# Encoder layer on Trainium2: the low part of each weight chunk written over its raw copy, deeper rings, and the short convolution summed in one bank

## The chip, the cores and the metric

The kernel runs on one Trainium2 chip, on 8 cores at once. The metric is the device time of the slowest core in microseconds (us). Every core streams the same weights and computes on its own piece of the sequence.

## What is computed

One layer of a streaming encoder: a half-step feed-forward block (FFN1), token mixing, a second feed-forward block (FFN2) and a gated per-layer input, each with a norm before and after. Width is 1024, the hidden width 2816, all numbers are float32.

```python
r = x + 0.5 * rms_norm(swiglu_ffn(rms_norm(x, norm_ffn1_pre), w_ffn1_gate_up, w_ffn1_down), norm_ffn1_post)
z = rms_norm(r, norm_mix_pre) @ w_in                     # q | k | v | b | c | xv
attn_out = attend(q, k, v)                               # 8 heads, own chunk + 2 before, sink in the denominator
conv_out, conv_state = gated_short_conv(b, c, xv, conv_prev, conv_w)
mixed = concatenate([rms_norm(attn_out), rms_norm(conv_out)]) @ w_out
r = r + rms_norm(mixed, norm_mix_post)
r = r + 0.5 * rms_norm(swiglu_ffn(rms_norm(r, norm_ffn2_pre), ...), norm_ffn2_post)
gate = sigmoid(rms_norm(r, norm_ple_pre) @ w_ple_gate)
r = r + rms_norm(gate * (p @ w_ple_proj), norm_ple_post)

def gated_short_conv(b_gate, c_gate, xv, conv_prev, conv_w):
    cin = c_gate * xv
    padded = concatenate([conv_prev, cin])
    conv = padded[0:t] * conv_w[0] + padded[1:t+1] * conv_w[1] + padded[2:t+2] * conv_w[2]
    return b_gate * conv, padded[-2:]
```

## The kernel before

**Chunks.** The weights come as 84 chunks of 1 MB (128 x 2048 float32), each used once: 0 to 21 the up projection of FFN1, 22 to 32 its down projection, 33 keys and values, 34 and 35 q, 36 and 37 c, 38 and 39 x, 40 and 41 b, 42 to 45 (`OUT`) the output projection, 46 to 78 (`FFN2`), 79 (`PROJ`), 80 to 83 (`GATE`). In FFN2 the steps run a0, b0, a1, b1, a2, d0, b2 and so on: a and b are the up projection of one pair of hidden blocks, d is its down projection, two pairs later.

**Split products.** Every product is taken as three, of high and low parts. So each chunk passes four stations: the queue SP loads it into a slot of the ring `raw`; ScalarE (ACT) copies it, rounded, into a slot of `whi` (`split`, L376, or in halves, `split_half`, L384); VectorE (DVE) subtracts, raw less high, into a slot of `wlo` (`split`, L663; halves L673); TensorE (PE) multiplies (L1072 to L1074; in the up stage L1088 and L1092). There are 6 raw slots, from chunk 51 on 9 (the three more are called `grown`), 4 high and 4 low slots. A load waits until the low part of its slot's last chunk is made (L305). The high copy runs 4 chunks ahead of PE and the low one 3.

**Order.** Each engine works through a list written out by hand. Where a split stands in that list is fixed, and an engine that waits lets nothing behind pass. In the up stage DVE, for each hidden block, forms the last block's product, takes up the gate and up sums out of the banks (`gate`, `up`, L706, L707, which free them for PE) and makes one low part (chunks 3 and 4 together in one step, L712).

**Mixing.** PE makes scores and c, x and b; DVE takes maxima pair by pair (`soften`, L837 to L842), ACT the exponentials (`exps`, L518). Then ACT loads the table of the roots (`load_roots`, L398) and copies transposed probabilities to `pT_turned` (L540), which PE needs for `turn_probs` 4 to 7, whose banks these copies free, and for `weigh` (L1238), the product with v. For the convolution DVE forms `cin` (c times x, L852), PE shifts it by one and by two rows (L1256, two banks), DVE multiplies each shifted copy by its tap (L888, L891), and GpSimd (POOL) forms the third tap (L358) and adds (L361, L364). `mixed` normalizes, PE transposes (`turn_mixed`), and chunk 42 follows.

**Norms.** After chunk 45 and after chunk 79 stands a norm over whole rows: `gain_rows` (L920), reciprocal, `r` (L943), transposes on PE (L1044), `xs` high on ACT (L601) and low on DVE (L950), and then the next chunk with each piece of `xs`. Half splits stand between these steps.

**FFN2.** DVE forms `h2` (L1007), PE transposes it, ACT makes the high part of `hs2` and DVE its low part (`hidden2_low`, L990), which the d steps need.

## Time and profile before

| | |
|---|---|
| time, median of 3 runs | 354.79 us (354.14 to 355.93) |
| the profiled execution's own time | 355.74 us |
| its span on core 0, the slowest | 353.8 us (other cores 350.8 to 352.6) |
| busy: PE, DVE, ACT, POOL | 335.2, 286.7, 245.8, 38.0 us |
| share of the span: PE, DVE, ACT, POOL | 95%, 81%, 69%, 11% |
| chain that ended last, by engine | PE 68%, DMA 11%, DVE 10%, ACT 6% |
| HBM | 92.34 MB read, 264 GB/s over the span |
| clock granted to PE, mean of core 0 | 0.992 of full speed |

PE is busy nearly throughout, so what can be won lies in its few idle stretches. The busy share of the others says how near an engine is to taking PE's place. The chain is followed back from the last instruction; where it names a transfer, that was the last thing for which some instruction waited, even if it waited for very little.

### The profile page before, as it was taken

The numbers are of one execution on the slowest core, as the hardware profiler recorded it, in microseconds if no ns is written. First come the engines' busy times: TensorE is split into PE (matmuls) and PEld (weight loads), VectorE is DVE, ScalarE is ACT, GpSimd is POOL, SyncE is SP. The second block draws the span as 40 slices with busy tenths as digits, with TensorE's granted clock in tenths as the row PEclk, the third lists the DMA queues.
The fourth block names the chain that finished last, engine by engine and source line by source line (L and its number), as shares of the span: only waits on it lengthen the run. The fifth ranks groups of instructions, "written<-read, shape, count | busy, mean of one in ns | idle before, by whom it ended". The sixth has DMA issues, their size and how long they took to land.

```text
span 353.8 us, 5041 instructions; the slowest of 8 cores (350.8 to 353.8 us)
## 1 busy us (share of the span) xinstructions
PE 335.2 (95%) x1958; PEld 282.8 (80%) x1958; DVE 286.7 (81%) x362; ACT 245.8 (69%) x337; POOL 38.0 (11%) x59
## 2 busy tenths in 40 slices
PE   8698999999999999999999998989999999998992
PEld 8597999999999999999986665655676676765672
DVE  1478999988888887358768976988999888888785
ACT  4765876666655584565588887759877777777873
POOL 0332222222222100000000030000000000000000
PEclk9999999999999999999999998999999999999998
DMA  6999999966577678985609993699999999999501
GB/s 108 344 302 343 329 326 320 350 237 225 206 233 239 227 251 267 283 317 205 237 0 268 339 359 117 215 295 332 335 338 344 335 343 347 342 346 320 212 0 44
DMA packets 15275, 93.58 MB, mean 264 GB/s; under 512 B 1936, under 2 KB 3282, under 8 KB 4436
## 3 DMA queue, kind: packets, MB, share of 16 engines
q1 hardware_dynamic: 15024, 91.88, 78.4%
q10 hardware_dynamic: 228, 1.38, 1.5%
q8 instruction: 15, 0.25, 0.3%
q14 instruction: 8, 0.07, 0.1%
HBM read 92.34 MB, written 0.92 MB: 264 GB/s over the span
## 4 chain that ended last, share of the span: by engine, by line
PE 68%; DMA 11%; DVE 10%; ACT 6%; issue 2%; SPq 2%; POOLq 0%; DVEq 0%; ACTq 0%
PE bank L1088 15%; PE bank L1072 9%; PE bank L1092 9%; PE bank L1138 9%; PE bank L1073 9%; PE bank L1074 9%; DMA grown<-w 6%; PE bank L1146 5%; DMA raw<-w 5%; DVE wlo L663 4%; ACT whi L376 3%; PE bank L1044 2%; DVE wlo L673 1%; SPq L311 1%; DVE r L943 1%
## 5 line engine op out<-in xcount | busy, mean ns | idle before, releaser
L663 DVE TENSOR_TENSOR wlo<-raw,whi 128x2048 fp32r<-128x2048 f32 x67 | 160.6, 2403 | 7.3 <-ACT whi L376 7.0
L376 ACT ACTIVATE whi<-raw 128x2048 fp32r<-128x2048 f32 x68 | 129.6, 1911 | 20.6 <-PE bank L1146 9.4
L1072 PE MATMUL bank<-whi,xs 128*96 128x512 f32 (+1 forms) x184 | 70.7, 384 | 2.3 <-DVE xs L881 1.2
L1088 PE MATMUL bank<-xs,whi 128*128 128x384 f32 x352 | 66.8, 341 | 4.4 <-ACT whi L414 1.9
L1073 PE MATMUL bank<-whi,xs 128*96 128x512 f32 (+1 forms) x184 | 68.4, 372 | 0.0
L1074 PE MATMUL bank<-wlo,xs 128*96 128x512 f32 (+1 forms) x184 | 68.2, 371 | 0.0
L1088 PEld LDWEIGHTS bank<-xs,whi 128*128 128x128 f32 x352 | 60.9, 188 | 5.4 <-ACT whi L414 2.2
L1092 PE MATMUL bank<-xs,wlo 128*128 128x192 f32 x352 | 42.8, 274 | 0.2 <-DVE wlo L663 0.2
L1092 PEld LDWEIGHTS bank<-xs,wlo 128*128 128x128 f32 x352 | 42.5, 191 | 0.5 <-DVE wlo L663 0.5
L1072 PEld LDWEIGHTS bank<-whi,xs 128*96 128x96 f32 x184 | 30.0, 163 | 14.6 <-issue 2.7
L1074 PEld LDWEIGHTS bank<-wlo,xs 128*96 128x96 f32 x184 | 29.9, 162 | 10.2
L1073 PEld LDWEIGHTS bank<-whi,xs 128*96 128x96 f32 x184 | 30.0, 163 | 8.0
L1138 PE MATMUL bank<-hs,whi 128*128 128x384 f32 x176 | 34.3, 339 | 0.0
L1138 PEld LDWEIGHTS bank<-hs,whi 128*128 128x128 f32 x176 | 29.9, 188 | 0.3 <-DVE hs L701 0.3
L663 DVE TENSOR_TENSOR wlo<-grown,whi 128x2048 fp32r<-128x2048 f32 x12 | 27.4, 2286 | 0.6 <-ACT whi L376 0.2
L425 ACT ACTIVATE half_b<-bank 128x384 f32<-128x384 f32 x22 | 10.7, 486 | 23.7 <-PE bank L1092 23.5
L376 ACT ACTIVATE whi<-grown 128x2048 fp32r<-128x2048 f32 x12 | 22.9, 1916 | 4.4 <-PE bank L1074 2.8
L352 POOL TENSOR_TENSOR gate<-gate,rstd 128x192 f32<-128x192 f32 x22 | 15.2, 691 | 73.4 <-DVE gate L706 66.8
L1146 PE MATMUL bank<-hs,wlo 128*128 128x192 f32 x176 | 22.8, 276 | 0.0
L1146 PEld LDWEIGHTS bank<-hs,wlo 128*128 128x128 f32 x176 | 21.7, 191 | 0.0
L1072 PE MATMUL bank<-whi,hs 128*96 128x512 f32 x44 | 17.4, 395 | 0.0
L1073 PE MATMUL bank<-whi,hs 128*96 128x512 f32 x44 | 17.3, 394 | 0.0
(162 smaller groups left out, 349.5 us busy)
## 6 DMA issues: line engine op xcount, KB each, us to landing
raw<-w SPq DMA_DIRECT2D x71, 1024.0 KB, 12.0
grown<-w SPq DMA_DIRECT2D x12, 1024.0 KB, 17.3
g_nat_sb<-g_nat ACTq DMA_DIRECT2D x1, 1152.0 KB, 12.6
raw<-w SPq DMA_DIRECT2D x2, 512.0 KB, 8.9
xT_sb<-xT SPq DMA_DIRECT2D x2, 384.0 KB, 7.1
x_nat_sb<-x_nat SPq DMA_DIRECT2D x1, 768.0 KB, 13.2
...
```

The source lines that it names most:

```text
L352: nc.gpsimd.tensor_tensor(gate1[:, f % 2], gate1[:, f % 2], rstd[:, 1], ALU.mult).then_inc(gate_scaled, 1)
L376: nc.scalar.activation(whi[:, c % SPLIT], raw_of(c), ACT.Copy).then_inc(hi_made, 1)
L425: nc.scalar.activation(half_b[:, f % 2], bank[:, f % 2 * 2:f % 2 * 2 + 2, N1:2 * N1], ACT.Copy)\
L663: nc.vector.tensor_tensor(wlo[:, c % SPLIT], raw_of(c), whi[:, c % SPLIT].bitcast(F32), ALU.subtract).then_inc(lo_made, 1)
L1044: return nc.tensor.transpose(dst, src, ident[0:n, 0:n])
L1072: nc.tensor.matmul(dst, x_hi, hi(c, at, n), start=start, stop=False)
L1073: nc.tensor.matmul(dst, x_lo, hi(c, at, n), start=False, stop=False)
L1074: return nc.tensor.matmul(dst, x_hi, lo(c, at, n), start=False, stop=stop)
L1088: nc.tensor.matmul(bank[:, f % 2 * 2 + part, 0:2 * N1], hi(f, (part * KD + k) * P, P), xs[:, k].rearrange("p a t -> p (a t)"), start=(k == ...
L1092: return nc.tensor.matmul(bank[:, f % 2 * 2 + part, 0:N1], lo(f, (part * KD + k) * P, P), xs[:, k, 0], start=False, stop=(k == KD - 1))
L1138: nc.tensor.matmul(bank[:, 4 + m % 2, 0:2 * N1], hi(c, at + i * P, P), hs[:, k + i].rearrange("p a t -> p (a t)"), start=(k + i == 0), sto ...
L1146: mm = nc.tensor.matmul(bank[:, 4 + m % 2, 0:N1], lo(c, at + i * P, P), hs[:, k + i, 0], start=False, stop=(k + i == KF - 1))
```

## The change

The low part of a chunk is written into the slot that holds its raw copy (`lows` and `raw` lie at one place). The ring has 8 slots, and from chunk 50 on 11. There are 6 slots for high parts. ACT makes the high part 6 chunks ahead and DVE the low part 5 ahead, except in the up stage (4 and 3 as before) and in the first steps of the down stage, where a table builds the lead up. A load now waits until PE has used its slot's last chunk. In the convolution DVE multiplies `cin` by two taps (98 x 512 each) ahead of the shift, PE adds both shifted products in one bank between chunks 40 and 41, POOL keeps one multiplication, and DVE adds its result. The store of `cin` and the high copy of chunk 45 stand ahead of ACT's copies of the probabilities. No DVE half split stands inside the two norms.

```diff
-RAW, SPLIT = 6, 4
-GROWN, MORE = FFN2 - 1, 3
...
+RAW, SPLIT = 8, 6
+LONG_RING = OUT + 8
+LONG_SLOTS = (8, 9, 2, 10, 3, 4, 5, 6, 7, 0, 1)
+MORE = len(LONG_SLOTS) - RAW
 WARM_UPS = 24
-HI_AHEAD, LO_AHEAD = 4, 3
+UP_HI_AHEAD, UP_LO_AHEAD = 4, 3
+DOWN_HI = {0: (4,), 1: (5,), 2: (6, 7), 3: (8,), 4: (9, 10)}
+DOWN_LO = {0: (3,), 1: (4,), 2: (5, 6), 3: (7,), 4: (8, 9)}
+HI_AHEAD, LO_AHEAD = 6, 5
...
-        wlo = sb("wlo", [P, SPLIT, W], F32R)
...
+            s = raw_slot(c)
+            return lows[:, s] if s < RAW else (low0, low1, low2)[s - RAW][:]
...
                     if before(c):
-                        sync.wait_ge(lo_made, before(c)[-1] + 1)
-                    if c == GROWN + RAW:
+                        sync.wait_ge(chunk_used, before(c)[-1] + 1)
+                    if c == LONG_RING:
                         sync.wait_ge(chunk_used, MIX + 9)
-                    if c == GROWN + RAW + 1:
+                    if c == LONG_RING + 1:
+                        sync.wait_ge(pv_done, 2)
+                        sync.wait_ge(conv_made, 1)
+                        sync.wait_ge(stored, 16)
+                    if c == LONG_RING + 3:
                         sync.wait_ge(m_scaled, 2)
...
-                nc.gpsimd.tensor_tensor(t_b[:], cin[0:NB], conv_w[:, 2], ALU.mult).then_inc(last_tap, 1)
-                pool.wait_ge(last_tap, 1)
-                pool.wait_ge(conv_step, 1)
...
-                pool.wait_ge(conv_step, 2)
-                nc.gpsimd.tensor_tensor(t_a[:], t_a[:], t_b[:], ALU.add).then_inc(conv_step, 2)
+                nc.gpsimd.tensor_tensor(t_b[:], cin[0:NB], conv_w[0:NB, 2], ALU.mult).then_inc(last_tap, 1)
...
-                split(OUT)
+                split(OUT + 2)
                 exps(3)
...
-                for at in ACT_TURNS:
+                act.wait_ge(cin_made, 1)
+                act.dma_start(cin_d, cin[0:NB]).then_inc(stored, 16)
+                split(OUT + 3)
...
-                act.dma_start(cin_d, cin[0:NB]).then_inc(stored, 16)
+                for at in ACT_TURNS[:3]:
+                    turned_copy(at)
                 for i, (n, b) in enumerate(MIXED):
                     if i:
-                        split_half(OUT + 2, 1)
-                        split(OUT + 3)
+                        split_half(FFN2, 1)
+                        split(FFN2 + 1)
                     act.wait_ge(conv_made if n else attn_made, 1)
...
+                    if i == 0:
+                        for at in ACT_TURNS[3:]:
+                            turned_copy(at)
+                        split_half(FFN2, 0)
...
+                split(FFN2 + 2)
+                split(FFN2 + 3)
...
-                post_norm(0, FFN2 - 1, FFN2 + 2)
-                operand(0, G_PRE2, {KD - 1: (FFN2 - 1 + HI_AHEAD,)})
...
+                        split(FFN2 + 5)
                         split(c - 1 + HI_AHEAD)
                     if FFN2 < c < PROJ - 2:
...
-                split_half(GATE + 1, 0)
-                post_norm(1, PROJ - 1, GATE + 1)
-                operand(1, G_PLE, {2: (GATE + 2,), KD - 1: (GATE + 3,)})
...
-                    nc.vector.tensor_tensor(wlo[:, c % SPLIT], raw_of(c), whi[:, c % SPLIT].bitcast(F32),
+                    nc.vector.tensor_tensor(low_of(c), raw_of(c), whi[:, c % SPLIT].bitcast(F32),
...
-                    for c in {0: (2,), 1: (3, 4)}.get(f, (f + LO_AHEAD,)):
+                    for c in {0: (2,), 1: (3,), 2: (4, 5)}.get(f, (f + UP_LO_AHEAD,)):
...
-                for c in (MIX + 5, MIX + 6, MIX + 7):
+                for c in (MIX + 7, MIX + 8, OUT):
                     split(c)
                 for pair in range(3):
...
-                split(MIX + 8)
...
+                dve.wait_ge(cin_made, 1)
+                dve.wait_ge(conv_cache_in, 16)
+                nc.vector.tensor_tensor(c_sb[:], cin[:], conv_w[:, 1], ALU.mult).then_inc(conv_step, 1)
+                nc.vector.tensor_tensor(t_a[:], cin[:], conv_w[:, 0], ALU.mult).then_inc(conv_step, 1)
+                split(OUT + 1)
                 soften(3)
-                split(OUT)
+                dve.wait_ge(shifted, 1)
+                dve.wait_ge(last_tap, 1)
+                nc.vector.tensor_tensor(t_b[:], bank[0:NB, SHIFT_BANK], t_b[:], ALU.add).then_inc(conv_step, 1)
...
+                dve.wait_ge(conv_step, 3)
+                dve.wait_ge(chunk_used, MIX + 9)
+                nc.vector.scalar_tensor_tensor(m_nat[:, 1], bank[0:NB, B_BANK], col(R_INV), t_b[:], ALU.mult, ALU.mult).then_inc(conv_made, 1)
...
-                        split_half(GATE + 1, 1)
...
-                split_half(FFN2 + 1, 1)
...
-                split(FFN2 + 2)
+                split_half(FFN2 + 3, 0)
...
-                split(FFN2 + LO_AHEAD)
+                split_half(FFN2 + 3, 1)
...
                         if j == 0:
-                            split(c + LO_AHEAD)
+                            for ahead in (FFN2 + 4, FFN2 + 5, c + LO_AHEAD):
+                                split(ahead)
...
-                split_half(GATE + 1, 0)
...
-                split(GATE + 2)
...
+                def shift_rows():
+                    pe.wait_ge(conv_step, 2)
+                    nc.tensor.matmul(bank[0:NB, SHIFT_BANK], shift[:, 0], c_sb[:], start=True, stop=False)
+                    nc.tensor.matmul(bank[0:NB, SHIFT_BANK], shift[:, 1], t_a[:], start=False, stop=True).then_inc(shifted, 1)
...
                 pe.wait_ge(scaled, 4)
-                columns(MIX + 7, B_BANK)
+                columns(MIX + 7, B_BANK, shift_rows)
...
-                for n, b in enumerate(SHIFT_BANKS):
-                    nc.tensor.matmul(bank[0:NB, b], shift[:, n], cin[:], start=True, stop=True).then_inc(shifted, 1)
+                pe.wait_ge(conv_step, 3)
+                turn_probs(4)
+                turn_probs(5)
                 pe.wait_ge(p_act, 1)
...
                 pe.wait_ge(p_dve, 1)
...
                 weigh(0)
+                pe.wait_ge(p_dve, 3)
+                turn_mixed(0)
                 pe.wait_ge(p_act, 5)
...
-                turn_mixed(0)
```

DVE in the mixing stage, from the maximum of pair 2 to that of pair 3. `nm` and `se` close a pair, `s_sb,mx<-bank,mask_sb` opens the next one. Before:

```order
L840 SCALAR_TENSOR_TENSOR nm<-mx,nsinks 96x2
L842 TENSOR_TENSOR se<-sinks_sb,nm 96x2
L663 TENSOR_TENSOR wlo<-raw,whi 128x2048
L852 SCALAR_TENSOR_TENSOR cin_sb<-bank,stat,c_sb 96x512
L837 ISA s_sb,mx<-bank,mask_sb 96x320
L837 ISA mx 96x1
L837 ISA s_sb,mx<-bank,mask_sb 96x320
L837 ISA mx 96x1
L840 SCALAR_TENSOR_TENSOR nm<-mx,nsinks 96x2
L842 TENSOR_TENSOR se<-sinks_sb,nm 96x2
L663 TENSOR_TENSOR wlo<-raw,whi 128x2048
```

The same stretch of the changed kernel:

```order
L852 SCALAR_TENSOR_TENSOR nm<-mx,nsinks 96x2
L854 TENSOR_TENSOR se<-sinks_sb,nm 96x2
L863 SCALAR_TENSOR_TENSOR cin_sb<-bank,stat,c_sb 96x512
L866 TENSOR_TENSOR c_sb<-cin_sb,conv_w_sb 98x512
L867 TENSOR_TENSOR t_a<-cin_sb,conv_w_sb 98x512
L677 TENSOR_TENSOR lows<-raw,whi 128x2048
L849 ISA s_sb,mx<-bank,mask_sb 96x320
L849 ISA mx 96x1
L849 ISA s_sb,mx<-bank,mask_sb 96x320
L849 ISA mx 96x1
L852 SCALAR_TENSOR_TENSOR nm<-mx,nsinks 96x2
L854 TENSOR_TENSOR se<-sinks_sb,nm 96x2
```

The low part (128x2048) of one chunk stood ahead of `cin` and one behind pair 3; now two products of `cin` and one low part stand between `cin` and pair 3.

ACT in the mixing stage, from the exponentials of the last pair (`s_sb,rs`) to the copies of transposed probabilities. Before:

```order
L518 ACTIVATE s_sb,rs<-s_sb,nm 96x320 x2
L534 ACTIVATE es<-se 96x8
L398 ACT_TABLE_LOAD
L398 ACTIVATE warm<-eps 128x1
L540 ACTIVATE pT_turned<-bank 128x288 x3
L376 ACTIVATE whi<-raw 128x2048
L540 ACTIVATE pT_turned<-bank 128x288 x2
```

The same stretch of the changed kernel:

```order
L525 ACTIVATE s_sb,rs<-s_sb,nm 96x320 x2
L541 ACTIVATE es<-se 96x8
L404 ACT_TABLE_LOAD
L404 ACTIVATE warm<-eps 128x1
L546 DMA cin<-cin_sb 96x512
L382 ACTIVATE whi<-raw 128x2048
L552 ACTIVATE pT_turned<-bank 128x288 x3
L562 ACTIVATE junk,stat<-m_nat 96x512
L564 ACTIVATE stat<-stat,eps 96x1
L552 ACTIVATE pT_turned<-bank 128x288 x2
```

A store and a whole high copy (of chunk 45) now stand between the table load and the first copy into `pT_turned`; the copy of a whole chunk that stood behind the third is gone.

DVE at the start of FFN2, from the first `h` (`h2` of pair 0) to the first `hs` (`hidden2_low(0)`, which chunk 51 needs). Before:

```order
L663 TENSOR_TENSOR wlo<-raw,whi 128x2048
L1007 SCALAR_TENSOR_TENSOR h<-bank,stat,sg 96x256
L663 TENSOR_TENSOR wlo<-raw,whi 128x2048
L663 TENSOR_TENSOR wlo<-grown,whi 128x2048
L990 TENSOR_TENSOR hs<-bank,hs 128x2x96
L663 TENSOR_TENSOR wlo<-grown,whi 128x2048
```

The same stretch of the changed kernel (`low` is a slot of the longer ring):

```order
L684 TENSOR_TENSOR lows<-raw,whi 128x1024
L1018 SCALAR_TENSOR_TENSOR h<-bank,stat,sg 96x256
L677 TENSOR_TENSOR low<-grown,whi 128x2048 x2
L677 TENSOR_TENSOR lows<-raw,whi 128x2048
L677 TENSOR_TENSOR low<-grown,whi 128x2048
L1001 TENSOR_TENSOR hs<-bank,hs 128x2x96
L677 TENSOR_TENSOR lows<-raw,whi 128x2048
```

Two whole low parts stood between `h` and `hs`, now four.

## Rows read from the trace of the kernel before

**Rows 1.** Waits of the queue SP, core 0: us in total, times, longest
```profile
SPq L311 <- DVE wlo L663: 244.6, 71, 14.1
```

**Rows 2.** Core 0 by stretches: us, busy by engine, PEclk, DMA share, GB/s
```profile
214.00:220.00 6.00, 5.06 (x20) 3.57 (x19) 3.18 (x7) 4.10 (x7) 0.00 (x0) 0.72 0.22 57
...
250.00:320.00 70.00, 70.00 (x314) 48.88 (x313) 63.95 (x44) 53.22 (x43) 0.00 (x0) 1.00 1.00 342
```

**Rows 3.** The same view of core 2
```profile
8.00:18.00 10.00, 7.51 (x41) 7.32 (x40) 5.23 (x7) 6.83 (x10) 3.09 (x4) 0.83 1.03 351
214.00:220.00 6.00, 6.00 (x32) 4.32 (x31) 5.10 (x8) 4.02 (x7) 0.00 (x0) 1.00 0.47 175
```

**Rows 4.** Groups by line, core 0, 234 to 320 us: busy us, mean ns
```profile
L663 DVE TENSOR_TENSOR wlo<-raw,whi 128x2048 fp32r<-128x2048 f32 x21 | 47.9, 2285 | 2.2 <-ACT whi L376 2.0
```

**Rows 5.** Timeline of ACT, core 0: start us, us, what [idle before]
```profile
320.82 1.93 ACT L376 ACTIVATE whi<-grown 128x2048 fp32r<-128x2048 f32 x1 [0.83 <-DMA grown<-w]
```

**Rows 6.** Timeline of PE in the up stage, core 0
```profile
34.37 3.09 PE L1088 MATMUL bank<-xs,whi 128*128 128x384 f32 x16 [0.97 <-DVE up L707]
```

**Rows 7.** Timeline of DVE in the up stage, core 0
```profile
28.62 4.89 DVE L663 TENSOR_TENSOR wlo<-raw,whi 128x2048 fp32r<-128x2048 f32 x2
...
39.65 2.68 DVE L663 TENSOR_TENSOR wlo<-raw,whi 128x2048 fp32r<-128x2048 f32 x1
```

**Rows 8.** Timeline of POOL, up stage, core 0
```profile
39.47 0.71 POOL L354 TENSOR_TENSOR up<-up,rstd 128x192 f32<-128x192 f32 x1
```

**Rows 9.** Timeline of POOL, mixing stage, core 0
```profile
202.99 1.29 POOL L358 TENSOR_TENSOR t_b<-cin_sb,conv_w_sb 96x512 f32<-96x512 f32 x1 [82.99 <-DVE cin_sb L852]
```

**Rows 10.** Timeline of DVE, mixing stage, core 0
```profile
199.58 2.28 DVE L663 TENSOR_TENSOR wlo<-raw,whi 128x2048 fp32r<-128x2048 f32 x1
201.78 0.74 DVE L852 SCALAR_TENSOR_TENSOR cin_sb<-bank,stat,c_sb 96x512 f32<-96x512 f32 x1
...
203.38 0.92 DVE L840 SCALAR_TENSOR_TENSOR nm<-mx,nsinks 96x2 f32<-96x2 f32 x1
```

**Rows 11.** Timeline of ACT, mixing stage, core 0
```profile
204.33 0.56 ACT L518 ACTIVATE s_sb<-s_sb,nm 96x320 f32<-96x320 f32 x1 [1.82 <-DVE nm L840]
...
207.06 0.99 ACT L540 ACTIVATE pT_turned<-bank 128x288 f32<-128x288 f32 x3
207.93 1.92 ACT L376 ACTIVATE whi<-raw 128x2048 fp32r<-128x2048 f32 x1
```

**Rows 12.** Timeline of PE, end of the mixing stage, core 0
```profile
209.08 4.07 PE L1238 MATMUL bank<-pT_turned,v_sb 96*128 96x384 f32 x12
...
215.22 0.67 PE L1072 MATMUL bank<-whi,xs 128*96 128x512 f32 x1 [0.94 <-DVE xs L881]
```

**Rows 13.** Timeline of PE, that norm and the first chunks of FFN2, core 0
```profile
232.57 0.30 PE L1044 MATMUL bank<-ident_sb,r 96*128 96x96 f32 x1 [1.18 <-DVE r L943]
...
233.75 0.44 PE L1072 MATMUL bank<-whi,xs 128*96 128x512 f32 x1 [0.27 <-DVE xs L950]
...
246.76 0.47 PE L1072 MATMUL bank<-whi,xs 128*96 128x512 f32 x1
...
249.61 0.39 PE L1072 MATMUL bank<-whi,hs 128*96 128x512 f32 x1
```

**Rows 14.** Timeline of DVE, start of FFN2, core 0
```profile
243.01 0.47 DVE L1007 SCALAR_TENSOR_TENSOR h<-bank,stat,sg 96x256 f32<-96x256 f32 x1
...
248.83 0.35 DVE L990 TENSOR_TENSOR hs<-bank,hs 128x192 fp32r<-128x192 f32 x1
```

**Rows 15.** Timeline of DVE in the last norm, core 0
```profile
337.04 1.22 DVE L673 TENSOR_TENSOR wlo<-raw,whi 128x1024 fp32r<-128x1024 f32 x1
```

**Rows 16.** Timeline of ACT in the last norm, core 0
```profile
334.23 1.91 ACT L376 ACTIVATE whi<-raw 128x2048 fp32r<-128x2048 f32 x1
```

**Rows 17.** Timeline of PE in the last norm, core 0
```profile
334.35 0.39 PE L1072 MATMUL bank<-whi,xs 128*96 128x512 f32 x1
...
338.63 0.45 PE L1072 MATMUL bank<-whi,xs 128*96 128x512 f32 x1 [0.38 <-DVE xs L950]
```

More of the change, by code:

```diff
@@ L461, in _ @@
                     if c < MIX - 1:
-                        split(c + HI_AHEAD)
+                        for ahead in DOWN_HI.get(c - DOWN1, (c - DOWN1 + HI_AHEAD,)):
+                            split(DOWN1 + ahead)
                     if c < DOWN1 + 2:
@@ L526, in _ @@
                 act.wait_ge(pre_inverted, 1)
-                nc.scalar.activation(c_sb[:], bank[0:NB, C_BANK], ACT.Copy, scale=col(R_INV)).then_inc(c_made, 1)
+                nc.scalar.activation(c_sb[0:NB], bank[0:NB, C_BANK], ACT.Copy, scale=col(R_INV)).then_inc(c_made, 1)
                 split(MIX + 4 + HI_AHEAD)
@@ L556, in _ @@
                                          scale=1.0 / DA).then_inc(m_rooted, 1)
+                    if i == 0:
+                        for at in ACT_TURNS[3:]:
+                            turned_copy(at)
+                        split_half(FFN2, 0)
+                    for k in range(4):
+                        kk = 4 * n + k
+                        act.wait_ge(m_turned, 2 * i + k // 2 + 1)
+                        nc.scalar.activation(xs2[:, kk, 0], bank[:, b[k // 2], k % 2 * NB:(k % 2 + 1) * NB], ACT.Copy,
+                                             scale=gT[:, G_ATTN + kk:G_ATTN + kk + 1]).then_inc(op_hi_made, 1)
                     for g in range(2 if i == 0 else 0):
@@ L561, in _ @@
                             .then_inc(o_made, 1)
-                    for k in range(4):
-                        kk = 4 * n + k
-                        act.wait_ge(m_turned, 2 * i + k // 2 + 1)
-                        nc.scalar.activation(xs2[:, kk, 0], bank[:, b[k // 2], k % 2 * NB:(k % 2 + 1) * NB], ACT.Copy,
-                                             scale=gT[:, G_ATTN + kk:G_ATTN + kk + 1]).then_inc(op_hi_made, 1)
-                split(FFN2)
-                split(FFN2 + 1)
+                split(FFN2 + 2)
+                split(FFN2 + 3)
                 def square_piece(s, i):
@@ L593, in post_norm @@
                     root_rows(s)
-                    split_half(ahead, 1)
+                    if s == 0:
+                        split_half(ahead, 1)
                 def operand(s, gain, after):
@@ L775, in _ @@
                     if c < MIX - 1:
-                        split(c + LO_AHEAD)
+                        for ahead in DOWN_LO.get(c - DOWN1, (c - DOWN1 + LO_AHEAD,)):
+                            split(DOWN1 + ahead)
                     for m in range(KD - 1):
```

88 lines of the change are left out of this document (35 added, 53 removed).

## The prediction

> **What bounds the kernel now.** I read the page first, for the shares; then the stretches of core 0 and of a second core, for PE and its clock; then the waits of the loading queue; and last the timelines around every place where PE stood idle.
>
> From 250 to 320 us PE is busy for all of the 70.00 us, while DVE has 63.95 and ACT 53.22 [rows 2]. There PE's own work is the bound: 2.85 us from chunk 50 to chunk 51 [rows 13]. A low part costs DVE 2.285 us [rows 4]. So the change can win nothing within FFN2 by being further ahead; only PE's idle stretches are to be had.
>
> The loading queue waits 244.6 us in all for low parts [rows 1], and the chain names a load of about 20 us near the end. That looks as if the ring were too short. But the high copy that waited for this load started at 320.82, after 0.83 us idle [rows 5], and PE had no idle time there. The queue's wait is the wait of a side with time to spare. Four more slots' worth of lead is cover, and I cost it at nothing. What hides it is PE's own 2.85 us a chunk; if that cover were gone, its price is the 0.83 us of rows 5, once.
>
> The clock is the second thing. Core 0 holds 0.72 of full speed from 214 to 220 us [rows 2], so part of it ran at 1.2 instead of 2.4 GHz; PE had just stood idle for 0.94 us [rows 12]. Half speed for 3.4 of the 6 us gives this mean, and costs about 1.6 us. Core 2 is at 1.00 there and had its fall between 8 and 18 us [rows 3]. The time is that of the slowest core, and such a fall is in core 0's; for the forecast I hold their number equal.
>
> **The change part by part** (after less before, in us, against the profiled execution's own 355.74 us, 0.95 above the median of 354.79).
>
> *Up stage.* PE waited 0.97 us at chunk 4 for DVE's `up` [rows 6], which stood behind two low parts of 4.89 us [rows 7]. Now one stands there, so the wait goes. The second low part moves behind the next `up`, which then comes late by some 0.3: **-0.7** (bounds -0.9 and -0.2).
>
> *Mixing, DVE.* Before, a low part ran from 199.58, `cin` from 201.78 for 0.74, and pair 3 was done when `nm` ended at 204.30 [rows 10]. Now `cin` starts at 199.6 and ends at 200.4. Two products of 98x512 follow, at 0.7 each by the row of `cin`, of the same length, and a low part of 2.2. POOL's product `t_b` lies beside them. It takes 1.29 us [rows 9]. What it does to DVE stands in `nm`: this tiny instruction took 0.92 us and ended at 204.30, where POOL ended at 204.28 [rows 9, 10]. In the up stage a low part of 2.68 us began at 39.65, while POOL worked until 40.18 [rows 7, 8]: 0.4 more than the 2.285 of rows 4. So a DVE instruction that reads two tiles in SBUF stands still while POOL works. I take the whole 1.29 (bounds 0 and 1.29): 200.4 + 1.4 + 1.3 + 2.2 gives 205.3 for the start of pair 3, and 1.1 for its two maxima and `nm`: 206.4 instead of 204.3. That is 2.1 later.
>
> The Trainium skill, "SBUF — State Buffer", section "SBUF: two separate sides", says that DVE with two SBUF inputs and GpSimd share a port pair as an exclusive lock, and the loser blocks fully. The trace agrees, by the 0.92 us above. Without that rule and those rows pair 3 would be 0.9 late, not 2.1, and the sum 1.2 less.
>
> *Mixing, ACT.* The exponentials of pair 3 waited for `nm` [rows 11]. Its copies into `pT_turned` began at 207.06, so they move to 209.1. Ahead of them now stand the store's issue and a high copy of 1.92 [rows 11]: first copies at 211.1, 4 later. The copy of 1.92 that lay behind them is gone, which gives a part back. Behind ACT stands PE: `turn_probs` 6 and 7 and `weigh` need these banks. The shift products, 1.9 us, now lie between chunks 40 and 41, so PE comes to `turn_probs` 6 at 208.7 to 209.2 and stands idle for 2 to 3 us. The third copy ends at 212.1; `weigh(0)` takes 2.0, the transposes of the convolution 0.5, `weigh(1)` 2.0 (half of 4.07 each [rows 12]), with 0.5 between them: chunk 42 starts at 217.2 instead of 215.22 [rows 12]: **+2.0** (bounds +0.7, POOL costing nothing, and +2.5). POOL's two additions and the convolution's way through PE and back are gone, but they lay on the old path, and the new one goes through pair 3.
>
> *Norm before FFN2.* A half split on DVE, 1.22 us long by its like in rows 15, stood between the two `gain_rows`; PE waited 1.18 for `r` [rows 13]. It is gone: **-1.0** (bounds -1.2 and -0.8), since ACT's statistics come in time for all but 0.2.
>
> *Start of FFN2.* Call S the start of chunk 46, 233.75 before; PE reached chunk 51 at 249.61, S + 15.9 [rows 13]. Five chunks of 2.85 are 14.25; the other 1.6 are transposes and small waits for low parts and `h`. The waits go, since the parts are made ahead and no high copy of ACT stands before its `sg`; I put PE's arrival at S + 14.8, an estimate between the two. Before, `h` ended at 243.48, S + 9.7, and `hs` two low parts later, at 249.18 [rows 14]. Now `h` ends at S + 7.7, a high copy of 1.9 earlier, and four low parts of 2.2 and `hs` follow: S + 16.8. PE waits 2 us there: **+0.9** (bounds -1.1, no wait at all, and +1.4). Behind it all is ahead again.
>
> *Last norm and gate.* ACT's high copy of 1.91 at 334.23 stood among the `xs` [rows 16], and a DVE half split of 1.22 too [rows 15]. Chunk 80 took from 334.35 to 338.63, 4.28 with two transposes, where 2.85 is its work [rows 13, 17]. Both are gone, and one more half split ahead of `r`: **-1.4** (bounds -1.6 and -0.9).
>
> *The rest.* DVE, ACT and PE do as many splits and products as before; the shift in one bank saves no matmul. Loads wait for PE instead of DVE, which is later, but on a longer ring.
>
> Sum: -0.7 + 2.0 - 1.0 + 0.9 - 1.4 = -0.2. That gives 355.5 against the execution's own time, and **354.6** at the median.
>
> **The rivals.**
> *A. A further fall of the clock.* PE stands idle for 2 to 3 us ahead of `turn_probs` 6 and for 2 at chunk 51. For: the fall on core 0 came after a shorter wait [rows 2, 12]. Against: core 2 went through the same place at full clock [rows 3]. One more on the slowest core is 1.6: 356.2.
> *B. POOL doesn't hold DVE up*, since DVE's products come first. Then -1.2: 353.4. Against it speak rows 9 and 10.
> *C. The clock falls less often in the slowest core*: -1.6, 353.0. For: core 2, whose fall lies near the start, had the shortest span.
> *D. The other side, well slower: the low part in place costs DVE more.* DVE now reads and writes one slot, which no row shows. Three FFN2 chunks are 3 low parts and 0.8 of `h` and `hs` [rows 14] against 8.55 of PE. It decides from 2.6 us a low part. The nearest dearer row is 2.68 [rows 7]: 0.3 us in each of 11 rounds, 3.3 in all, 358. Against: the same bytes are read and written.
> *E. The lead pays*, because loads on some core come late in a way that core 0 doesn't show, or the start of FFN2 does not wait: 2 to 3 less, 351.8.
>
> **How the numbers follow.** Forecast 0.42, A 0.19, B 0.13, C 0.09, D 0.08, E 0.09. A difference of 0.5%, 1.8 us, is about what a measurement of this kernel can tell from none: faster is under 353.0, slower over 356.6. Faster: E, half of C, a third of B and a tail of the forecast, 0.26. Slower: D, a third of A and a tail of the forecast for bounds that add up, 0.19. Same: 0.55. The forecast's own bounds, taken together as few go one way at once, give 353.0 to 356.0. The range reaches to A and E: 351.8 to 356.9, which leaves out D and the outer part of E.
>
> **What would show it.** The wait of 0.97 at chunk 4 is gone. `t_a` or `c_sb` on DVE shows over 1 us instead of 0.7. Exponentials of pair 3 start near 206.4, the first `pT_turned` copy near 211, chunk 42 near 217. No wait of 1 us stands in the norm; PE waits about 2 us at chunk 51 for `hs`; chunk 80 takes about 3 us. DVE's low part stays at 2.28 us. I am wrong if loads were the bound after all (PE denser in FFN2 than its 2.85), if the low part in place is dearer, or if PE's new waits bring the clock down on every core.

## The result, and the profile after

The changed kernel takes 356.64 us (median), the kernel before 354.94 us over the same sessions. The ratio of the two, each session compared with its own runs of the kernel before, is 1.0036, 95% interval 1.0024 to 1.0048. So the change makes the kernel a little slower; the forecast was 354.6 against 354.79, no change. The profiled execution was the quickest of its kernel, 354.35 us. All ratios leave out the executions in which a whole die ran at a lower clock, which happens with every kernel.

The page of the changed kernel, core 6: busy time, share and count by engine; the chain; two groups by line.

```profile
span 352.6 us, 5033 instructions; the slowest of 8 cores (348.6 to 352.6 us)
PE 334.1 (95%) x1958; PEld 282.7 (80%) x1958; DVE 288.1 (82%) x362; ACT 245.0 (69%) x336; POOL 35.5 (10%) x57
...
PE 77%; DVE 9%; ACT 7%; DMA 3%; issue 2%; POOL 1%; SPq 1%; DVEq 0%; ACTq 0%
...
L677 DVE TENSOR_TENSOR lows<-raw,whi 128x2048 fp32r<-128x2048 f32 x70 | 168.0, 2404 | 7.1 <-ACT whi L382 6.6
...
L677 DVE TENSOR_TENSOR low<-grown,whi 128x2048 fp32r<-128x2048 f32 x10 | 22.7, 2284 | 1.7 <-ACT whi L382 1.5
```

The page hardly differs: a low part written over its raw copy costs what it cost, 2284 ns in the long ring against 2285 [rows 4]. (The 2404 ns of `lows` are a mean over the whole kernel, in which this group had 2403 before.) What differs shows only by stage and by core. Each length below runs from the first PE instruction of one stage to the first of the next, worked out from the timelines of all 8 cores:

| stage on PE, us | before | after |
|---|---|---|
| chunks 0 to 5 | 31.6 to 33.5, mean 32.1 | 30.5 to 31.8, mean 31.0 |
| scores to `weigh(0)` | 17.63 | 20.1 to 21.6, mean 20.6 |
| `weigh(0)` to chunk 42 | 6.14 | 4.40 on cores 4 and 7; 5.4 to 5.7 on the six others |
| chunk 42 to 46 | 16.95 (18.5 on cores 0, 5) | 15.97 |
| chunk 46 to 51 | 15.87 (17.43 on core 1) | 16.84 |
| chunk 51 to `PROJ` | 80.74 (81.2 on core 6) | 80.75 (82.2 on core 3) |
| `PROJ` to PE's end | 16.91 | 15.36 |

On cores 4 and 7 the new kernel is 348.6 and 349.3 us long, shorter than every core before (350.8 to 353.8). On the six others a stretch right behind PE's new wait ran at the lower clock; such a stretch is called a fall below. The windows of the changed kernel over that place, of cores 0, 1, 4 (the row behind core 0's is its window at chunk 51, and the last is core 3's there). Columns: stretch, us, busy time of PE, PEld, DVE, ACT, POOL with counts, PEclk, DMA share, GB/s.

```profile
207.00:217.00 10.00, 8.05 (x28) 4.93 (x29) 5.06 (x10) 7.46 (x17) 0.00 (x0) 0.83 1.00 325
246.00:254.00 8.00, 5.86 (x27) 4.18 (x28) 8.00 (x6) 5.89 (x5) 0.00 (x0) 1.00 0.98 307
...
207.00:217.00 10.00, 7.04 (x26) 4.12 (x25) 4.98 (x13) 7.53 (x17) 0.00 (x0) 0.83 0.97 332
...
207.00:217.00 10.00, 8.75 (x40) 5.71 (x41) 6.80 (x11) 8.77 (x19) 0.00 (x0) 1.00 1.00 320
...
246.00:254.00 8.00, 6.14 (x21) 4.26 (x22) 8.00 (x6) 4.98 (x3) 0.00 (x0) 0.79 0.92 303
```

The same window of the kernel before, core 4 (as five others) and core 5; core 0 has its fall there too [rows 2]:

```profile
207.00:217.00 10.00, 8.48 (x39) 5.03 (x38) 6.75 (x14) 8.70 (x18) 2.54 (x2) 1.00 0.52 192
...
207.00:217.00 10.00, 8.47 (x31) 5.30 (x30) 5.71 (x13) 7.65 (x15) 1.76 (x2) 0.83 0.40 138
```

Two cores of eight before, six of eight after. Now PE's timeline. Changed kernel, core 4, which kept its clock:

```profile
208.06 0.70 PE L1054 MATMUL bank<-ident_sb,s_sb 96*96 96x96 f32 x6 [2.49 <-ACT pT_turned L552]
208.75 2.18 PE L1253 MATMUL bank<-pT_turned,v_sb 96*128 96x384 f32 x6
211.12 0.52 PE L1054 MATMUL bank<-ident_sb,xn 96*128 96x96 f32 x4 [0.19 <-DVE xn L892]
211.48 2.13 PE L1253 MATMUL bank<-pT_turned,v_sb 96*128 96x384 f32 x6
213.15 0.69 PE L1082 MATMUL bank<-whi,xs 128*96 128x512 f32 x1
...
229.12 0.45 PE L1082 MATMUL bank<-whi,xs 128*96 128x512 f32 x1 [0.26 <-DVE xs L965]
...
245.97 0.45 PE L1082 MATMUL bank<-whi,hs 128*96 128x512 f32 x1 [2.15 <-DVE hs L1001]
```

The same kernel, core 0, which lost it:

```profile
208.95 0.70 PE L1054 MATMUL bank<-ident_sb,s_sb 96*96 96x96 f32 x6 [2.29 <-ACT pT_turned L552]
209.65 3.86 PE L1253 MATMUL bank<-pT_turned,v_sb 96*128 96x384 f32 x6
213.35 0.49 PE L1054 MATMUL bank<-ident_sb,xn 96*128 96x96 f32 x4
213.68 2.13 PE L1253 MATMUL bank<-pT_turned,v_sb 96*128 96x384 f32 x6
215.35 0.69 PE L1082 MATMUL bank<-whi,xs 128*96 128x512 f32 x1
```

Both waited the forecast 2 to 3 us for ACT's copies into `pT_turned`. Then the same six products took 2.18 us on one core and 3.86 on the other: 1.7 us, of which 0.4 comes back on the wait for `xn`. The waits at chunk 51 are 2.15 us too.

The forecast's row-level marks. DVE and POOL of the changed kernel, core 4, mixing:

```profile
196.84 0.69 DVE L866 TENSOR_TENSOR c_sb<-cin_sb,conv_w_sb 98x512 f32<-98x512 f32 x1
197.45 1.77 DVE L867 TENSOR_TENSOR t_a<-cin_sb,conv_w_sb 98x512 f32<-98x512 f32 x1
199.15 2.28 DVE L677 TENSOR_TENSOR lows<-raw,whi 128x2048 fp32r<-128x2048 f32 x1
...
202.28 0.16 DVE L852 SCALAR_TENSOR_TENSOR nm<-mx,nsinks 96x2 f32<-96x2 f32 x1
```
```profile
197.29 1.39 POOL L370 TENSOR_TENSOR t_b<-cin_sb,conv_w_sb 96x512 f32<-96x512 f32 x1 [80.41 <-DVE cin_sb L863]
```

`t_a` took 1.77 us beside POOL's product and `c_sb`, of the same length, 0.69 ahead of it. ACT of the same core:

```profile
194.78 1.92 ACT L382 ACTIVATE whi<-raw 128x2048 fp32r<-128x2048 f32 x1 [4.43 <-DMA raw<-w]
...
203.11 0.55 ACT L525 ACTIVATE s_sb<-s_sb,nm 96x320 f32<-96x320 f32 x1
...
205.82 1.90 ACT L382 ACTIVATE whi<-raw 128x2048 fp32r<-128x2048 f32 x1
207.62 0.99 ACT L552 ACTIVATE pT_turned<-bank 128x288 f32<-128x288 f32 x3
```

The first row was not in the forecast: ACT waits 4.43 us for the load of chunk 43, and everything behind it on ACT waits too. `nm` of pair 3 ended at 202.44, its exponentials began at 203.11. Before, ACT waited for no load between 180 and 212 us. The load itself did not come later than before: on core 0 it landed at 195.7 us, 198.8 before. ACT asks for it sooner, since the high copy runs 6 chunks ahead: before, it stood behind the first three copies into `pT_turned`, at 207.93 [rows 11], and now it stands ahead of all exponentials.

DVE at the start of FFN2, the same core; four low parts stand between `h` and `hs` (compare rows 14), as forecast:

```profile
236.27 0.48 DVE L1018 SCALAR_TENSOR_TENSOR h<-bank,stat,sg 96x256 f32<-96x256 f32 x1 [0.66 <-ACT sg L640]
236.67 4.48 DVE L677 TENSOR_TENSOR low<-grown,whi 128x2048 fp32r<-128x2048 f32 x2
241.07 2.28 DVE L677 TENSOR_TENSOR lows<-raw,whi 128x2048 fp32r<-128x2048 f32 x1
243.27 2.28 DVE L677 TENSOR_TENSOR low<-grown,whi 128x2048 fp32r<-128x2048 f32 x1
245.47 0.35 DVE L1001 TENSOR_TENSOR hs<-bank,hs 128x192 fp32r<-128x192 f32 x1
```

### The profile page after: what moved, and what is told of

Read it like the earlier page. It is cut to its first block, busy times and chain, and to the rows that moved or that the text cites. A ratio compares the mean times of both kernels' runs of the same rounds, so it can differ in the third digit from the quotient of the medians.

```text
span 352.6 us, 5033 instructions; the slowest of 8 cores (348.6 to 352.6 us)
## 1 busy us (share of the span) xinstructions
PE 334.1 (95%) x1958; PEld 282.7 (80%) x1958; DVE 288.1 (82%) x362; ACT 245.0 (69%) x336; POOL 35.5 (10%) x57
## 4 chain that ended last, share of the span: by engine, by line
PE 77%; DVE 9%; ACT 7%; DMA 3%; issue 2%; POOL 1%; SPq 1%; DVEq 0%; ACTq 0%
PE bank L1098 15%; PE bank L1082 12%; PE bank L1084 11%; PE bank L1083 11%; PE bank L1148 9%; PE bank L1102 9%; PE bank L1156 5%; DMA raw<-w 3%; ACT whi L382 3%; DVE lows L677 3%; PE bank L1054 2%; DVE low L677 2%; PE bank L1253 2%; ACT s_sb L525 1%; ACT L404 1%
## 5 line engine op out<-in xcount | busy, mean ns | idle before, releaser
L677 DVE TENSOR_TENSOR lows<-raw,whi 128x2048 fp32r<-128x2048 f32 x70 | 168.0, 2404 | 7.1 <-ACT whi L382 6.6
L382 ACT ACTIVATE whi<-raw 128x2048 fp32r<-128x2048 f32 x72 | 137.0, 1910 | 22.9 <-PE bank L1084 10.3
L1084 PE MATMUL bank<-lows,xs 128*96 128x512 f32 (+1 forms) x152 | 56.2, 370 | 0.0
L1102 PE MATMUL bank<-xs,lows 128*128 128x192 f32 x352 | 42.8, 274 | 0.0
L1102 PEld LDWEIGHTS bank<-xs,lows 128*128 128x128 f32 x352 | 42.5, 191 | 0.3 <-DVE lows L677 0.3
L1084 PEld LDWEIGHTS bank<-lows,xs 128*96 128x96 f32 x152 | 24.5, 161 | 8.5
L677 DVE TENSOR_TENSOR low<-grown,whi 128x2048 fp32r<-128x2048 f32 x10 | 22.7, 2284 | 1.7 <-ACT whi L382 1.5
L1156 PE MATMUL bank<-hs,lows 128*128 128x192 f32 x176 | 22.8, 276 | 0.0
L1156 PEld LDWEIGHTS bank<-hs,lows 128*128 128x128 f32 x176 | 21.7, 191 | 0.0
L382 ACT ACTIVATE whi<-grown 128x2048 fp32r<-128x2048 f32 x9 | 17.2, 1914 | 2.3 <-PE bank L1084 2.3
```

Of the source, the lines that this page charges most:

```text
L382: nc.scalar.activation(whi[:, c % SPLIT], raw_of(c), ACT.Copy).then_inc(hi_made, 1)
L677: nc.vector.tensor_tensor(low_of(c), raw_of(c), whi[:, c % SPLIT].bitcast(F32), ALU.subtract).then_inc(lo_made, 1)
L1084: return nc.tensor.matmul(dst, x_hi, lo(c, at, n), start=False, stop=stop)
L1102: return nc.tensor.matmul(bank[:, f % 2 * 2 + part, 0:N1], lo(f, (part * KD + k) * P, P), xs[:, k, 0], start=False, stop=(k == KD - 1))
L1156: mm = nc.tensor.matmul(bank[:, 4 + m % 2, 0:N1], lo(c, at + i * P, P), hs[:, k + i, 0], start=False, stop=(k + i == KF - 1))
```

## The experiments

The theory: without the clock's falls the change wins over 1 us, and PE's two new waits bring falls on nearly every core, of which the slowest decides the time. The rival: the waits themselves, or late loads, are the loss. Unless said otherwise each edit is made to the changed kernel, and a ratio is to the kernel before.

**The changed kernel again**, unedited, for a second profile.

> The changed kernel as it is, beside the next ones on the same chip. 356 us, ratio 1.001 to 1.005; half-clock records behind the wait ahead of turn_probs 6 on most cores.

Measured: 1.0059 (1.0036 to 1.0081). In this second profile seven cores of eight have a fall in mixing (`weigh(0)` to chunk 42 takes 5.4 to 7.3 us; 4.40 on core 5), three at chunk 51. A fall costs 1.0 to 2.9 us, by how long it lasts and how much work it meets: in the window 207 to 217 us the mean clock of the six cores that fell was 0.83 in the first profile, and in the second it was 0.66 on cores 0, 1 and 7.

**Keep PE busy in the two waits, and take neither wait away.** Idle products of no use run where PE would stand idle.

```diff
                 turn_probs(5)
+                pe.wait_ge(v_made, 2)
+                stay_warm(8, V_BANK)
                 pe.wait_ge(p_act, 1)
...
                     if kind == "d":
+                        if j == 0:
+                            stay_warm(8, 2)
                         pe.wait_ge(h2_lo_made, j + 1)
```

> The changed kernel with 8 idle-time matmuls (128x128, about 0.24 us each by the rows of the 9 that stand before the norm, 2.17 us) into a bank that is rewritten anyway, ahead of turn_probs 6 and ahead of chunk 51. No wait is taken away: PE computes nothing useful in them. Theory 'clock' (what the change wins is eaten because PE's new waits, 2.2 to 3.0 us and 2.15 us, bring the granted clock to half on more cores): no half-clock record behind these two places, slowest cores near 349 to 350 us instead of 352 to 355, time 352 to 353.5, ratio to the kernel before 0.992 to 0.996. Theory 'path' (the waits themselves cost the time, the clock falls as it did before): the same time as the changed kernel, 356, ratio 1.002 to 1.006.

Measured: 0.9947 (0.9929 to 0.9966). Core 0, the two windows, then PE's timeline (L1090 are the idle products):

```profile
207.00:217.00 10.00, 8.69 (x48) 5.95 (x47) 6.28 (x12) 8.74 (x19) 0.00 (x0) 1.00 1.01 325
246.00:254.00 8.00, 7.73 (x43) 5.76 (x42) 8.00 (x6) 5.81 (x5) 0.00 (x0) 1.00 0.97 316
```
```profile
206.96 1.98 PE L1090 MATMUL bank<-ones 128*128 128x128 f32 x16
210.06 0.70 PE L1054 MATMUL bank<-ident_sb,s_sb 96*96 96x96 f32 x6 [1.11 <-ACT pT_turned L552]
210.75 2.17 PE L1253 MATMUL bank<-pT_turned,v_sb 96*128 96x384 f32 x6
```

PE gets to its useful work no sooner: scores to `weigh(0)` takes 20.5 us on average, against 20.6. But all 8 cores show 1.00 in both windows, and the six products take 2.17 us. That alone is 0.9% against the changed kernel's ratio, 3.2 us, and turns slower into faster. It shows the theory: the clock's fall costs more than the rest of the change wins.

**Fill the first wait only.**

> e1 with the idle-time matmuls only ahead of turn_probs 6, not ahead of chunk 51. By the traces of the changed kernel (13 of 16 cores fell to half clock in mixing, 4 of 16 at chunk 51, each about 1.3 to 2.9 us) nearly all of e1's gain should come from the first place: 354 to 355, ratio 0.995 to 0.998.

Measured: 0.9972 (0.9956 to 0.9988). No fall in mixing, two of eight at chunk 51 (80.74 becomes 82.35 on cores 0 and 5). So the first wait brings 0.64 of the 0.9%. The 0.25 left for the second is less certain, as the intervals of the two builds overlap.

**The same filling in the kernel before**, two idle products ahead of `turn_mixed(0)` and four ahead of chunk 42.

> The kernel before with 2 idle-time matmuls (128x128) ahead of the transposes of the convolution and 4 ahead of chunk 42, where PE waits 0.58 and 0.94 us. Theory 'clock': the kernel before has its own falls there (2 of 8 cores in its trace), so the slowest core gets 1 us faster, ratio 0.994 to 0.999; the matmuls cost at most 0.2 us where they are longer than the wait. With the clock held in both, the change is then worth e1_fill over this one: 0.995 to 0.999. Theory 'path': ratio 1.000 to 1.001.

Measured: 1.0004 (0.9985 to 1.0024). Core 0, the old place and the next norm:

```profile
207.00:217.00 10.00, 9.84 (x54) 6.73 (x52) 6.98 (x14) 9.13 (x19) 2.54 (x2) 1.00 0.62 220
228.00:238.00 10.00, 8.35 (x41) 6.02 (x40) 6.70 (x19) 4.77 (x13) 0.00 (x0) 0.83 0.99 306
```

The ratio is outside the 0.994 to 0.999 that the theory gave and is the number of its rival; alone it doesn't speak for the theory. The trace says why nothing was won: the falls are gone at the old place, but cores 0, 1 and 3 have one at the norm, where PE stood idle for 1.16 us (core 1 alone before). So filling gains where the new waits are, and not here. That a fall removed comes up again at the next short wait is a reading of core 0; one profile doesn't show it.

**Shorten the first wait instead**: ACT makes the high part of chunk 45 behind all five copies into `pT_turned`, not ahead of them, and the first half of chunk 46's later too.

```diff
                 act.dma_start(cin_d, cin[0:NB]).then_inc(stored, 16)
-                split(OUT + 3)
...
-                for at in ACT_TURNS[:3]:
+                for at in ACT_TURNS:
                     turned_copy(at)
                 for i, (n, b) in enumerate(MIXED):
                     if i:
+                        split_half(FFN2, 0)
                         split_half(FFN2, 1)
...
                     if i == 0:
-                        for at in ACT_TURNS[3:]:
-                            turned_copy(at)
-                        split_half(FFN2, 0)
+                        split(OUT + 3)
```

> The changed kernel with ACT's high copy of chunk 45 moved behind its five copies of turned probabilities and behind the square and root of the convolution, and the half copy of chunk 46 behind the oT copies. PE's wait ahead of turn_probs 6 should fall from 2.3 to 0.4 us. Theory 'path': chunk 42 starts 1.0 us earlier on every core, ratio 1.000 to 1.002. Theory 'clock': besides, the fall behind this wait gets rarer (6 of 8 cores in the changed kernel's trace, 2 of 8 before), the chunk 51 wait stays: 354 to 355, ratio 0.996 to 1.000.

Measured: 0.9968 (0.9944 to 0.9991). PE of core 0:

```profile
208.71 0.70 PE L1052 MATMUL bank<-ident_sb,s_sb 96*96 96x96 f32 x6 [0.44 <-ACT pT_turned L551]
...
220.31 0.55 PE L1052 MATMUL bank<-ident_sb,xn 96*128 96x96 f32 x4 [0.76 <-DVE xn L890]
```

The wait is 0.4 to 1.2 us and no core falls there (core 4 has a fall at chunk 51). Scores to `weigh(0)` is 18.9 us on average, 1.7 less, but 1.0 of it comes back as a wait for the convolution's `xn`. Two routes to the same end, filling and shortening, give nearly the same time.

**Take away the second wait only**: `hs` of pair 0 moves ahead of the later high copy on ACT and ahead of two low parts on DVE, and `h` of pair 1 ahead of the next two. The DVE part:

```diff
-                            for ahead in (FFN2 + 4, FFN2 + 5, c + LO_AHEAD):
-                                split(ahead)
+                            split(FFN2 + 4)
+                            split(FFN2 + 5)
+                            hidden2_low(0)
+                            split(c + LO_AHEAD)
+                        if j == 1:
+                            split(c - 1 + LO_AHEAD)
+                            split(c + LO_AHEAD)
...
```

> The changed kernel with hs of pair 0 (ACT high part, DVE low part) made ahead of the parts of chunks 52 and 53, and h of pair 1 ahead of those of 53 and 54. PE's wait of 2.15 us at chunk 51 should go on every core. Both theories: chunk 51 starts 2 us earlier relative to chunk 46, ratio 0.996 to 0.999. 'Clock': no half-clock record near 248 us; the runs in which the slowest core is above 354 us get rare.

Measured: 0.9992 (0.9965 to 1.0019), just above what was expected. Chunk 46 to 51 falls from 16.84 to 14.52 us, 2.3 less, and 1.1 of it is paid back in FFN2 (81.8 instead of 80.75 at best). All 8 cores have a fall in mixing in this profile.

**Both moves.**

> Both moves together. If they add up: -1.0 in mixing, -2.1 at chunk 51 and fewer falls of the clock: 352 to 353.5, ratio 0.992 to 0.996, against 1.0036 of the changed kernel. If the waits only move (PE meets chunk 42 or the norm later), above 0.998.

Measured: 0.9931 (0.9901 to 0.9961), as expected. Two cores of eight still have a fall in mixing, the two that waited longest there, 1.51 us; another falls near 322 us, where PE had waited 2.17 us for `hs`.

**Take the late load off ACT's path**: the first build with filler, and ACT takes the exponentials of pairs 0 to 2 ahead of the high copy of chunk 43.

```diff
-                split(MIX + 4 + HI_AHEAD)
                 for pair in range(3):
                     exps(pair)
+                split(MIX + 4 + HI_AHEAD)
```

> e1_fill with ACT's exponentials of pairs 0 to 2 (and the table load ahead of them) put before its high copy of chunk 43. In the changed kernel ACT waits 3.6 to 4.6 us for the load of chunk 43, as the load had to wait until PE had used chunk 35 (before: until its low part was made). If that late load costs time on the path, the exponentials fill the wait, pair 3's exponentials start when its maxima are there (0.4 to 1.1 us earlier) and what is left of PE's wait falls from 1.0 to about 0.2: 0.7 us less than e1_fill, ratio 0.991 to 0.994. If the late load is hidden behind DVE's maxima, nothing: 0.9947.

Measured: 0.9907 (0.9883 to 0.9931). ACT's longest waits between 180 and 212 us, core 0: the changed kernel, then this one.

```profile
ACT whi L382 <- DMA raw<-w: 4.2, 1, 4.2
```
```profile
ACT s_sb L525 <- DVE nm L852: 3.6, 2, 1.9
```

The wait for the load is gone; scores to `weigh(0)` takes 19.8 to 19.9 us on six of eight cores and 20.0 on average, against 20.5 in the first build with filler. So ACT's wait for this load, costed at nothing, was a real term: 0.6 us of the stage. The ratio is 0.4% lower, 1.4 us, but the two intervals meet.

**Take POOL's product away**: with the filler, DVE forms the third tap behind pair 3.

> e1_fill with the third tap multiplied by DVE behind pair 3 instead of by POOL. If POOL's product blocks DVE, t_a goes from 1.78 us to 0.7 and pair 3 starts 1.1 us earlier; ACT's exponentials of pair 3 are held by ACT's own work until 0.1 to 0.7 us before, so the path gains 0.2 to 0.7 us at most, ratio 0.992 to 0.995. If not, DVE gets 0.7 us more work and the ratio is that of e1_fill, 0.9947, or a little above.

Measured: 0.9949 (0.9930 to 0.9968), as with filler alone. DVE and ACT of core 0:

```profile
199.72 0.68 DVE L865 TENSOR_TENSOR t_a<-cin_sb,conv_w_sb 98x512 f32<-98x512 f32 x1
```
```profile
197.77 1.92 ACT L380 ACTIVATE whi<-raw 128x2048 fp32r<-128x2048 f32 x1 [4.73 <-DMA raw<-w]
```

`t_a` is 0.68 us instead of 1.77: POOL did hold it up for 1.1 us. But pair 3's exponentials wait for ACT, which waits for its load, so nothing is won. (Core 0 had a fall in mixing here in spite of the filler, as the only one of eight.)

**The same with the exponentials moved.**

> e5 and e6 together: exponentials ahead of the late load, the third tap on DVE, idle-time matmuls in both waits. In e6 alone the 1.1 us that DVE won (t_a 0.68 instead of 1.79) was lost again, because ACT, late by the load, was not there. With ACT on time (e5: it waited 1.7 us for the maxima of pair 3) the 1.1 us should now reach PE, if nothing else holds it: but PE's 8 idle-time matmuls fill the wait of e5 already, so less than 1.1 can be seen, 0.3 to 0.9: 352.0 to 352.5, ratio 0.988 to 0.991. If the block of DVE never was on the path, 0.9907 as e5.

Measured: 0.9922 (0.9892 to 0.9953), above what was expected and the same as without the POOL edit (0.9907) within the intervals. Scores to `weigh(0)` is 19.67 to 20.07 us on seven cores; here the filler itself sets PE's length. POOL's 1.1 us could not be found in the time of any build.

**All moves.** First `hs`, exponentials and third tap with a filler in mixing alone; then those with the copies moved (and the high copy of chunk 47 a little later) and no filler; then the latter with four idle products.

> e9 with the earlier hs of e3 in place of the idle-time matmuls ahead of chunk 51. e3 alone showed the wait of 2.15 us gone but hardly a gain in time (0.9992 against 1.0036 and 1.0059 of the changed kernel), as the clock fell on all 8 cores in mixing. With the clock held there the 2.1 us should be seen in full: 350 to 350.5, ratio 0.982 to 0.986. If only the clock mattered: as e9.

> All four moves (copies ahead of the high copy of chunk 45, with the copy of chunk 47 now behind the square of the attention part, so that PE's wait of 0.76 us at chunk 44 in e2 goes; earlier hs; exponentials first; tap on DVE), and no idle-time matmul. If the waits are gone, no filler is needed: PE waits under 0.5 us ahead of turn_probs 6, chunk 42 starts 2 us earlier than in the changed kernel, half-clock records on at most 2 of 8 cores after 100 us: 349.5 to 351, ratio 0.980 to 0.986.

> e11 with 4 idle-time matmuls (1 us) ahead of turn_probs 6. If the clock still falls in e11 on some core in most runs, this is 0.5 to 1 us faster; if not, it is the same or up to 0.5 us slower, as the matmuls take PE's time where no wait is left.

Measured: 0.9894 (0.9865 to 0.9923), 0.9912 (0.9878 to 0.9945), 0.9919 (0.9889 to 0.9948). The first two miss what was expected by 0.3 and 0.5%. The first, 352.53 us, has the lowest ratio of the builds with all the work, but the intervals of the others overlap it. With four moves, scores to `weigh(0)` is 18.3 to 18.4 us on seven cores and one core of eight falls in mixing, so filler adds nothing. But chunk 51 to `PROJ`, 80.75 us in the changed kernel, is now 82.5 to 87.3, and 81.7 to 84.7 in the first of these builds. Four moves, core 1: ACT's wait from 250 to 325 us, and PE at 322:

```profile
ACT whi L380 <- DMA raw<-w: 8.9, 8, 1.7
```
```profile
322.39 0.44 PE L1088 MATMUL bank<-whi,hs 128*96 128x512 f32 x1 [3.39 <-DVE hs L1002]
```

In the changed kernel ACT waits for no load there. What was won ahead of FFN2 seems to be lost to the loads. A part of the loss is again the clock's: in each of the three profiles two cores have a fall near 322 us, where PE had waited 2.0 to 3.1 us (core 1 above waited 3.39 and kept its clock).

**Are they the bound?** The second and the first of these builds, and the exponentials' build as a control, with half of the load of six chunks of FFN2 left out. These kernels do not compute the layer: ACT copies the half that it has twice, so that all work but the loading keeps its size.

> e11 with the loads of six chunks of FFN2 (56, 58, 60, 62, 64, 66) cut to half; ACT copies the half it has twice and DVE subtracts the high copy from itself, so all other work keeps its size, and those chunks' products are not the reference's. e11 wins 2.3 us at chunk 51 and 2 in mixing, but its stretch from chunk 51 to PROJ took 82.5 to 87.3 us on the cores, 80.75 in the changed kernel, with ACT waiting for loads up to 2 us each. Theory 'loads' (PE has caught up with the loads there): 3 MB less is 9 us of loading, the stretch falls to 81.8 (80.75 and the 0.9 that pair 1's h costs), time 349.5 to 350.5, ratio 0.980 to 0.984. Theory 'clock or order' (something else in that stretch): no change, 0.9912.

> e10 with the same six half loads. e10's stretch took 81.7 to 84.7 us. 'Loads': 81.8 on all cores, 1 us less on the slowest, ratio 0.984 to 0.987. Otherwise 0.9894.

> The control: e5 with the same six half loads. In e5 and in the changed kernel the stretch took 80.76 us on all cores, PE's own work, so the loads are not the bound there. 'Loads' theory: no change, 0.989 to 0.993 (e5: 0.9907). If half loads help here too, then they act through something else (traffic, power), and e13 says nothing on the loads.

Measured: 0.9857 (0.9840 to 0.9873), 0.9870 (0.9845 to 0.9896), and the control 0.9905 (0.9886 to 0.9923). The second is not clear of its counterpart with full loads (0.9894); the first is clear of its own (0.9912), though it gained less than expected. Chunk 51 to `PROJ` is 81.66 to 81.87 us on all cores in the first, 81.8 in the second, 80.77 as before in the control. ACT of the first, core 1, the same stretch:

```profile
ACT whi L386 <- PE bank L1096: 8.8, 13, 0.9
ACT sg L643 <- PE bank L1096: 6.1, 8, 0.8
```

No load is waited for. So with four moves, where PE reaches chunk 51 at 243.5 us on average instead of 248.2, the loads are the bound and cost 2 us (0.0055 of the time), with the falls near 322 us, of which none is left; in the control, at 247, they cost nothing. Whether the memory or the one queue sets their rate was not tried.

## Why the prediction was wrong

The forecast held 354.6 against 354.79; measured is slower by 0.36%, 356.1 on the same base. That is rival A, priced at 356.2, and it had a chance of 0.19. That its number fits is luck in part: the falls cost about twice its 1.6, and the rest of the change brought over 1 us more than the forecast gave it.

**The step that failed** is "for the forecast I hold their number equal", a term for the clock of nothing, where it cost some 3 us. The text had the two waits, their length (2 to 3 us and 2 us) and the row of a fall behind a shorter one [rows 2, 12], and yet priced A as one fall more on the slowest core. In the profiles of the changed kernel 13 of 16 cores have a fall in mixing, and 4 of 16 at chunk 51; before, 2 of 8 and none (one at the norm ahead of it). Over the timed runs of the changed kernel 26% of the cores' executions had a mean clock under 0.9815 (48% when it was taken again; in the first profile core 4, without a fall, has 0.998 and core 5, with one, 0.993); of the kernel before, and with filler, about 1%. What filling returned is 3.2 us (0.0089 of 354.94). The argument against A, that core 2 passed at full clock [rows 3], was one core of eight and a wait of 0.94 us, not of 2.5. The text also counted a fall at the start like any other. One near 12 us stands on five of eight cores before, but chunks 0 to 5 took 31.6 us on cores 2, 6 and 7 with it and on core 5 without: it costs little, and a fall in mixing 1.0 us or more.

The terms, after less before, on cores without a fall:

| term | forecast | measured |
|---|---|---|
| up stage | -0.7 | about -0.8 for chunks 3 to 5: 0.97 at chunk 4 gone, 0.40 left at chunk 5; the stage is 1.1 shorter on average, its uneven start included |
| mixing | +2.0 | +0.9 to +1.1 (scores to chunk 42: 23.77 to 24.62 and 24.89) |
| norm | -1.0 | -1.0 |
| start of FFN2 | +0.9 | +1.0, the wait for `hs` 2.15 |
| last norm | -1.4 | -1.55 |
| clock | 0 | +1.0 to +2.9 for each fall in mixing, 1.5 to 2.3 at chunk 51 |
| sum | -0.2 | about -1.4 without the clock, +1.3 as measured |

*Up, norm, last norm.* Mechanism and size held. The 0.40 us left:

```profile
36.02 3.10 PE L1098 MATMUL bank<-xs,whi 128*128 128x384 f32 x16 [0.40 <-DVE up L718]
```

*Mixing* was mis-sized, by the last step of its sum. Cores differ by some us in when they get there, so the count is from the first scores: core 0 before, core 4 of the changed kernel.

```profile
191.45 1.86 PE L1207 MATMUL bank<-kall,qT 64*96 64x320 f32 x12
```
```profile
188.26 1.86 PE L1217 MATMUL bank<-kall,qT 64*96 64x320 f32 x12
```

From there the forecast had the exponentials of pair 3 at 14.95 us, `weigh(0)` at 20.65 and chunk 42 at 25.75; measured are 14.85, 20.49 and 24.89. So the path up to `weigh(0)` held within 0.2 us, and the 5.1 us behind it were 4.40, as the transposes of the convolution and the steps between overlap. But the exponentials came in time by luck. `nm` ended at 14.18, 0.8 sooner than forecast, though `t_a` lost its 1.1 us as forecast; ACT, which had stood 4.43 us for a load, took the exponentials up 0.67 us behind it. The end of the wait was ACT's, not DVE's. The Trainium skill, "SBUF — State Buffer", section "SBUF: two separate sides", has the loser of the shared port pair block fully. The trace agrees, 1.77 us beside POOL and 0.68 without it. As a price of the time it was wrong all the same.

*"The rest"* held the second failed step. Loads wait for PE instead of DVE, "which is later, but on a longer ring". At chunk 43 the longer ring didn't cover it, because ACT's list now needs the chunk before the exponentials. The slot's last chunk is 35, whose low part DVE made at 159.3 us on core 0 and which PE used until 183.5; the load, issued then, landed at 195.7. ACT waits 3.6 to 4.6 us for it on the eight cores. Taking the wait off the path gives 0.6 us in the stage, and 1.4 by ratios whose intervals meet.

*Rivals.* B: POOL does hold DVE up, and no build without its product was faster than its counterpart: neither the mechanism nor the price of B came. C: the falls in mixing became more, not fewer. D: refuted, 2284 ns. E, the lead pays: it didn't, since chunk 51 to `PROJ` is as long as before, 80.75 against 80.74, and the start of FFN2 did wait.

What stays open: why cores with the same wait differ. Core 4 waited 2.49 us and kept its clock, core 0 waited 2.29 and lost it. The runs give a share of cores per place, not a rule. Which part of ACT's wait for chunk 43 is due to the later release of the slot and which to the longer lead was not tried apart. Nor was POOL's block tried in a build whose DVE alone sets the end. Why the builds with `hs` moved take 81.8 and not 80.75 from chunk 51 to `PROJ` with loads out of the way was not taken apart; a wait of 0.9 us near 254 us, new in them, is most of it.
